# Tap products in pairs, another PE order in the mixer, and another order of the last FFN pair

## The diff under test

It has three parts. (1) `prod` gets the layout `[tap pair, token, 2]`: the two taps of a pair are neighbours in memory, a 32nd tap of zeros is set once, ScalarE makes 14 taps of every tile, GpSimd the other 17 in two instructions, VectorE none. The reduction runs over both dimensions of the taps. (2) PE's program order in the mixer: the mean of `conv` is one block of matmuls behind `out_b(0)` and `group_map(1)`, and no `out_b` is cut in halves. (3) In the last pair of the FFN the value copy is issued ahead of the wait for the taps, the low part of the last down weights comes behind the gate work of that pair, all of `down(PAIRS - 2)` ahead of the last turn, and the last down projection does all passes on the high weights before those on the low ones.

```diff
-ACT_TAPS = (10, 13, 13, 13)
-DVE_TAPS = (11, 0, 0, 0)
+ACT_TAPS = 14
+TAP_PAIRS = (TAPS + 1) // 2
...
-        with nc.sbuf_tensor("prod", [P, 2, TAPS, N1], F32) as prod:
+        with nc.sbuf_tensor("prod", [P, 2, TAP_PAIRS, N1, 2], F32) as prod:
...
+        def product(j, k):
+
+            return prod[:, j % 2, k // 2, :, k % 2]
...
+            for b in range(2):
+                nc.gpsimd.memset(product(b, TAPS), 0.0).then_inc(pad_made, 1)
...
-                tap_products(nc.gpsimd, j, pool_first(j), TAPS).then_inc(pool_product, 1)
+                row = u[:, j, :]
+                for first, last, parities in ((ACT_TAPS, TAPS - 1, 2), (TAPS - 1, TAPS, 1)):
+                    pairs = (last - first) // parities
+                    windows = bass.AP(tensor=row.tensor, offset=row.offset + first,
+                                      ap=[list(row.ap[0]), [parities, pairs], [1, parities], [1, N1]])
+                    w = col("conv_w", j * TAPS + first, last - first).rearrange("p (a b) -> p a b", b=parities)
+                    nc.gpsimd.tensor_tensor(
+                        prod[:, j % 2, first // 2:first // 2 + pairs, :, 0:parities].rearrange("p a t b -> p a b t"),
+                        windows, w.unsqueeze(3).broadcast_to([P, pairs, parities, N1]),
+                        ALU.mult).then_inc(pool_product, 1)
...
-                for k in range(ACT_TAPS[j]):
+                for k in range(ACT_TAPS):
...
+                if i == PAIRS - 1:
+                    value_copy(i)
                 act.wait_ge(taps_done, 2 * i + 2)
...
-                if i == PAIRS - 1:
-                    value_copy(i)
...
-                nc.vector.tensor_reduce(conv[:, j, :], prod[:, j % 2, :, :].rearrange("p k t -> p t k"), AXIS.X,
+                nc.vector.tensor_reduce(conv[:, j, :], prod[:, j % 2].rearrange("p a t b -> p t a b"), AXIS.XY,
                                         ALU.add).then_inc(conv_done, 1)
...
-            products(0)
-            gated(1)
-            tap_sum(0)
-            products(1)
-            gated(2)
-            tap_sum(1)
-            products(2)
-            gated(3)
-            tap_sum(2)
-            products(3)
-            tap_sum(3)
+            for j in range(1, CT):
+                gated(j)
+                tap_sum(j - 1)
+            tap_sum(CT - 1)
...
-                if i + 1 < PAIRS:
+                if i + 1 < PAIRS - 1:
                     lo_part("down", i + 1)
 
+
+            lo_part("down", PAIRS - 1)
...
             group_map(0)
+            out_b(0)
+            group_map(1)
             pe.wait_ge(made, 3)
             pe.wait_ge(b_copied, CT - 1)
-            pe.wait_ge(conv_done, CT - 1)
-            channel_mean(LN_MEAN_BANK, conv, range(CT - 1))
-            out_b(0, range(half))
-            group_map(1)
-            out_b(0, range(half, KT))
             pe.wait_ge(conv_done, CT)
-            channel_mean(LN_MEAN_BANK, conv, (CT - 1,)).then_inc(ln_mean_done, 1)
+            channel_mean(LN_MEAN_BANK, conv, range(CT)).then_inc(ln_mean_done, 1)
             out_b(1)
             group_map(2)
             pe.wait_ge(b_copied, CT)
             pe.wait_ge(csq_done, 2)
             channel_mean(LN_VAR_BANK, csq, range(CT)).then_inc(ln_var_done, 1)
-            out_b(2, range(half))
             group_map(3)
-            out_b(2, range(half, KT))
+            out_b(2)
             out_b(3)
...
+            def last_down():
+
+                g, w = down_operands(PAIRS - 1)
+                pe.wait_ge(unit_hi, SPLIT_OF["down", PAIRS - 1] + 1)
+                pe.wait_ge(gv_ready, PAIRS)
+                for h in range(2):
+                    for a in range(2):
+                        for part in g:
+                            nc.tensor.matmul(bank[DOWN_BANK[h]][:, :], part[:, a, :],
+                                             w[0][:, a, h * BANK:(h + 1) * BANK], start=False, stop=False,
+                                             skip_group_check=True)
+                pe.wait_ge(down_lo, PAIRS)
+                for h in range(2):
+                    for a in range(2):
+                        mm = nc.tensor.matmul(bank[DOWN_BANK[h]][:, :], g[0][:, a, :],
+                                              w[1][:, a, h * BANK:(h + 1) * BANK], start=False, stop=a == 1,
+                                              skip_group_check=True)
+                    mm.then_inc(sums_done, 1)
...
-            down(PAIRS - 2, DOWN_STEPS[:1])
+            down(PAIRS - 2)
             turn(PAIRS - 1)
-            down(PAIRS - 2, DOWN_STEPS[1:])
-            down(PAIRS - 1)
+            last_down()
```

More of the change, by code:

```diff
@@ L193, in hybrid_block @@
         act_product = sem("act_product")
-        dve_product = sem("dve_product")
+        pad_made = sem("pad_made")
         pool_product = sem("pool_product")
@@ L328, in _ @@
                                     base=0, pattern=[[-1, P]], channel_multiplier=1).then_inc(ident_made, 1)
+            for b in range(2):
+                nc.gpsimd.memset(product(b, TAPS), 0.0).then_inc(pad_made, 1)
             pool.wait_ge(table_loaded, 16)
             for j in range(CT):
-                if pool_first(j) == TAPS:
-                    continue
                 pool.wait_ge(u_done, j + 1)
@@ L408, in _ @@
                     act.wait_ge(conv_done, j - 1)
-                for k in range(ACT_TAPS[j]):
+                for k in range(ACT_TAPS):
                     if k == 0:
-                        nc.scalar.activation(prod[:, j % 2, k, :], u[:, j, k:k + N1], ACT.Identity,
+                        nc.scalar.activation(product(j, k), u[:, j, k:k + N1], ACT.Identity,
                                              scale=col("conv_w", j * TAPS + k),
@@ L414, in _ @@
                     else:
-                        nc.scalar.activation(prod[:, j % 2, k, :], u[:, j, k:k + N1], ACT.Copy,
+                        nc.scalar.activation(product(j, k), u[:, j, k:k + N1], ACT.Copy,
                                              scale=col("conv_w", j * TAPS + k)).then_inc(act_product, 1)
@@ L549, in gated @@
                                         ALU.mult).then_inc(u_done, 1)
[L551 to L554, removed]
             def tap_sum(j):
[L558 to L562, removed]
-                nc.vector.tensor_reduce(conv[:, j, :], prod[:, j % 2, :, :].rearrange("p k t -> p t k"), AXIS.X,
-                                        ALU.add).then_inc(conv_done, 1)
-            products(0)
-            gated(1)
-            tap_sum(0)
-            products(1)
-            gated(2)
-            tap_sum(1)
-            products(2)
-            gated(3)
-            tap_sum(2)
-            products(3)
-            tap_sum(3)
+                dve.wait_ge(pad_made, 2)
+                dve.wait_ge(act_product, ACT_TAPS * (j + 1))
+                dve.wait_ge(pool_product, 2 * (j + 1))
+                nc.vector.tensor_reduce(conv[:, j, :], prod[:, j % 2].rearrange("p a t b -> p t a b"), AXIS.XY,
+                                        ALU.add).then_inc(conv_done, 1)
+            for j in range(1, CT):
+                gated(j)
+                tap_sum(j - 1)
+            tap_sum(CT - 1)
             dve.wait_ge(ln_mean_done, 1)
@@ L839, in turn, with down_operands, down @@
                 mm.then_inc(turned, 1)
-            DOWN_STEPS = ((0, 0), (0, 1), (1, 0), (1, 1))
-            def down(i, steps=DOWN_STEPS):
+            def down_operands(i):
                 s = SPLIT_OF["down", i]
                 w = [part[:, s % SPLIT, :].rearrange("p (a n) -> p a n", a=2) for part in (w_hi, w_lo)]
+                return [g[:, i % 2] for g in (gv_hi, gv_lo)], w
+            def down(i):
+                g, w = down_operands(i)
                 pe.wait_ge(down_lo, i + 1)
@@ L848, in down @@
                 pe.wait_ge(gv_ready, i + 1)
[L849 to L856, removed]
+                for h in range(2):
+                    for a in range(2):
+                        mm = three_passes(bank[DOWN_BANK[h]][:, :], [part[:, a, :] for part in g],
+                                          [part[:, a, h * BANK:(h + 1) * BANK] for part in w], False, False)
@@ new lines, in down @@
+                mm.then_inc(down_used, 1)
+            def last_down():
[9 more added lines that the diff above has]
+                pe.wait_ge(down_lo, PAIRS)
+                for h in range(2):
+                    for a in range(2):
+                        mm = nc.tensor.matmul(bank[DOWN_BANK[h]][:, :], g[0][:, a, :],
+                                              w[1][:, a, h * BANK:(h + 1) * BANK], start=False, stop=a == 1,
+                                              skip_group_check=True)
+                    mm.then_inc(sums_done, 1)
```

## The program it belongs to

```python
def _conformer_conv_mixer(a_val, a_gate, conv_w, conv_b, ln_g, ln_b):
    h = a_val * jax.nn.sigmoid(a_gate)
    h = _causal_dwconv(h, conv_w, conv_b)          # 31 taps, 512 channels
    h = _layernorm(h, ln_g, ln_b)
    return jax.nn.silu(h)

h = _rmsnorm(x, norm_mix_g)
a_val, a_gate, b_in = jnp.split(h @ w_in, [D_CONV, 2 * D_CONV], axis=-1)
ya = _conformer_conv_mixer(a_val, a_gate, ...)
yb = _multiscale_pool_mixer(b_in, pool_w, pool_scale)   # four groups, windows 2, 4, 8, 16
x = x + jnp.concatenate([ya, yb], axis=-1) @ w_out
h = _rmsnorm(x, norm_ffn_g)
gate, val = jnp.split(h @ w_up, 2, axis=-1)             # 2816 channels each
gate = _causal_dwconv(gate, conv_f_w, conv_f_b)         # 3 taps
x = x + (jax.nn.silu(gate) * val) @ w_down
out = _rmsnorm(x, norm_final_g)
```

## Where the time went without the edit

| what | before |
|---|---|
| time, median of 3 runs | 190.22 us |
| the profiled execution's own time | 192.02 us |
| its span (slowest core; all cores 186.5 to 190.2) | 190.2 us |
| mean granted TensorE clock on that core | 0.925 |
| PE busy | 166.1 us (87%) |
| VectorE (DVE) busy | 131.9 us (69%) |
| ScalarE (ACT) busy | 94.7 us (50%) |
| GpSimd (POOL) busy | 25.5 us (13%) |
| moved by DMA | 47.40 MB, mean 249 GB/s |

### Profiler output for the unedited kernel

One profiled execution on the slowest core, in us unless ns is written; L12 is line 12 of the kernel. 1 busy time (PEld: TensorE's weight loads), 2 busy tenths in 40 slices (PEclk: granted clock), 3 DMA queues, 4 the chain that ended last, 5 costly groups with the idle time before them and its releaser, 6 DMA issues.

```text
span 190.2 us, 2990 instructions; the slowest of 8 cores (186.5 to 190.2 us)
## 1 busy us (share of the span) xinstructions
PE 166.1 (87%) x1164; PEld 157.1 (83%) x1164; DVE 131.9 (69%) x160; ACT 94.7 (50%) x169; POOL 25.5 (13%) x35
## 2 busy tenths in 40 slices
PE   7579999905589999899999999999999999994780
PEld 7379999905589999799999999989898989893650
DVE  0563599999933165689696969696969696978303
ACT  3232856294013859791637373737373737352420
POOL 3001956298600000000000000000000000000000
PEclk9859999995857999999999999999999999999588
DMA  6999999999999747999999999999999920000003
GB/s 149 152 390 315 327 336 333 314 351 329 338 339 346 224 186 210 265 303 322 281 284 314 338 339 319 339 336 324 357 329 327 339 98 0 3 0 0 0 0 110
DMA packets 7501, 47.40 MB, mean 249 GB/s; under 512 B 832, under 2 KB 1216, under 8 KB 2112
## 3 DMA queue, kind: packets, MB, share of 16 engines
q1 hardware_dynamic: 7488, 47.22, 77.3%
HBM read 46.69 MB, written 0.52 MB: 248 GB/s over the span
## 4 chain that ended last, share of the span: by engine, by line
DVE 29%; PE 23%; issue 23%; ACT 18%; DMA 5%; SPq 1%; DVEq 0%; ACTq 0%
DVE w_lo L599 14%; ACT w_hi L378 13%; DVE conv L563 9%; PE bank L751 7%; PE bank L707 6%; DMA ring<-units 5%; PE bank L812 4%; ACT taps L484 3%; DVE gate L634 2%; PE bank L806 2%; DVE taps L642 2%; ACT silu L493 2%; PE bank L743 1%; PE bank L863 1%; DVE y L681 1%
## 5 line engine op out<-in xcount | busy, mean ns | idle before, releaser
L599 DVE TENSOR_TENSOR w_lo<-ring,w_hi 128x2048 fp32r<-128x2048 f32 x22 | 49.5, 2286 | 4.5 <-ACT w_hi L378 4.5
L378 ACT ACTIVATE w_hi<-ring 128x2048 fp32r<-128x2048 f32 x22 | 41.7, 1896 | 0.0
L806 PE MATMUL bank<-xg,ring 128*128 128x130 f32 x352 | 41.4, 275 | 0.0
L806 PEld LDWEIGHTS bank<-xg,ring 128*128 128x128 f32 x352 | 40.4, 191 | 0.3 <-ACT xg L453 0.2
L484 ACT ACTIVATE taps<-gate,par 128x128 f32<-128x128 f32 x22 | 9.7, 487 | 43.7 <-DVE gate L634 43.7
L563 DVE TENSOR_REDUCE conv<-prod 128x130 f32<-128x4030 f32 x4 | 30.7, 7686 | 0.0
L812 PE MATMUL bank<-w_hi,x_hi 128*128 128x256 f32 x88 | 24.9, 283 | 1.3 <-DVE w_lo L599 1.3
L812 PE MATMUL bank<-w_hi,x_lo 128*128 128x256 f32 x88 | 24.6, 280 | 0.0
L812 PE MATMUL bank<-w_lo,x_hi 128*128 128x256 f32 x88 | 24.6, 279 | 0.0
L707 PE MATMUL bank<-xn,ring 128*128 128x160 f32 (+1 forms) x160 | 21.2, 294 | 0.0
L707 PEld LDWEIGHTS bank<-xn,ring 128*128 128x128 f32 x160 | 21.1, 190 | 0.0
(11 more groups left out here) (83 smaller groups left out, 163.7 us busy)
## 6 DMA issues: line engine op xcount, KB each, us to landing
ring<-units SPq DMA_DIRECT2D x42, 1024.0 KB, 13.8
ring<-units SPq DMA_DIRECT2D x2, 512.0 KB, 8.8
x<-x_t SPq DMA_DIRECT2D x2, 320.0 KB, 3.9
fin_g<-final_g SPq DMA_DIRECT2D x1, 512.0 KB, 10.2
pw<-pool_w SPq DMA_DIRECT2D x1, 256.0 KB, 21.1
out<-y SPq DMA_DIRECT2D x1, 256.0 KB, 2.2
out<-y SPq DMA_DIRECT2D x2, 128.0 KB, 2.1
par<-table SPq DMA_DIRECT2D x1, 159.0 KB, 5.1
```

Source lines behind the costliest of these rows:

```text
L378: nc.scalar.activation(w_hi[:, s % SPLIT, :], ring[:, n % RING, :], ACT.Copy).then_inc(unit_hi, 1)
L599: nc.vector.tensor_tensor(w_lo[:, s % SPLIT, :], ring[:, n % RING, :], w_hi[:, s % SPLIT, :].bitcast(F32), ALU.subtract).then_inc(value_lo ...
L806: mm = nc.tensor.matmul(pair_of(FGATE_BANK[i % 2], N1)[:, t, :], w[:, t, k, :], x1g[:, k, :], start=k == 0, stop=k == KT - 1)
```

## Expected

VectorE's tap sums were taken to set the mixer's pace, with PE's wait and half clock costing time at the end. 190.2 - 9.7 - 4.0 = 176.5 us, stated as 177.0 us; range 173.0 us to 184.0 us.

## On the chip

Run time went down by 7.7%.

The changed kernel takes 175.51 us (median of 4 runs) against 190.3 us; the ratio is 0.9231, with a 95% interval of 0.919 to 0.9271. It is faster by 7.7%, about 14.6 us. One of the four runs on either side (188.83 us and 200.26 us) was far slower than the other three, in the changed kernel with two cores at a mean granted clock of 0.86 to 0.87, and the ratio and the 14.6 us leave these two out.

The account below looks back on a forecast made before the run.

Parts of the forecast that it names:

- The sum's rate: VectorE's tap sums in the mixer: reading touching pairs costs 1.1 ns per element instead of 1.91 ns, 4.5 us a sum.
- The slower path: Pairs read no faster, sums take 8 us, the mixer loses 3.4 us, the tail gives nothing: 193.5 us; chance of slower 0.03.
- The cadence: Mixer tiles: from 7.9 us to some 5 us each, products limiting next; last sum ends near 43.4 us instead of 53.1 us.
- the step that failed: After the last tap sum: the norm, the output projection and the FFN move up by 9.7 us.
- The weights: Weight transfers still come in time, as they ended near 157 us and idled in the mixer.
- the 0.5 us allowed for transfers that bind: Whole kernel: 177.0 us said instead of the summed 176.5 us, as transfers may bind a little.
- The end: Last FFN pair: earlier gate work and value copy fill PE's wait of 3.4 us to 3.8 us; 4.0 us saved.
- The wait that remains: Kernel's end, after the turn at 175.6 us: PE still waits 1.1 us for the products.
- The base: Whole kernel before the change: 190.2 us, from which the savings of 9.7 us and 4.0 us were subtracted.

## Afterwards

### Why the prediction was right, and where its sizes were off

The main cause of the measured 14.6 us is the layout of the tap products. VectorE's sum over the taps used to step 520 bytes from one tap to the next and took 7686 ns for 4030 elements; with the two taps of a pair side by side it takes 4478 ns for 4160. When only the layout was put back into the changed kernel, a sum took 7974 ns and the whole kernel 190.8 us, the same as before the change (ratio 0.9996). That it is no more, though the new end stayed in, is because that kernel's last sum ends even later than before the change, at 55.89 us against 53.12 us. On the slowest cores of the profiles the sums end 10.67 us earlier; the work of PE right behind them is 2.56 us shorter, as its clock is no longer low after a long wait; and the new order of the kernel's end is worth 4.06 us.

**The sum's rate.** Forecast were 1.1 ns per element and 4.5 us a sum, by taking the difference between a strided sum and an unstrided subtraction for the cost of the stride. Measured: 1.08 ns and 4.48 us. This step was right. The slower path that the forecast named, sums of 8 us, a mixer 3.4 us longer and an end that gives nothing, would have been 193.6 us by its own terms (193.5 us stands there); with the old layout put back the sums took 7.97 us and the last ended 2.8 us later than before the change, but the end still gave its gain. The Trainium skill, in "SBUF — State Buffer", section "Door 1: The DMA port swizzle (why `[64,N]` ≈ `[32,N]`)", says that SBUF is read by lines of 16 bytes and that reads keep their full rate if at least two of them in a row fall into one line. The trace agrees: two elements of 4 bytes side by side were enough for 1.08 ns against 1.92 ns. Other steps between the taps were not run.

**The cadence.** Forecast were some 5 us a tile, with the products as the next limit, and a last sum that ends near 43.4 us, 9.7 us earlier. Measured: 4.90 us a tile, set by ScalarE's 14 products and sigmoid, and an end at 42.45 us, 10.67 us earlier on the slowest cores. The term was 1.0 us too small. Its own parts would have given less than 43.4 us: a first sum at 22.19 + 1 = 23.2 us, three more starts 5 us apart and a sum of 4.5 us end at 42.7 us. The sums started at 23.45, 28.35, 33.25 and 37.96 us; the last start follows by only 4.71 us, since no tile has to be gated ahead of it.

**Behind the last sum: the step that failed.** The prediction moved the norm, the output projection and the FFN up by exactly the 9.7 us of the sums, as a rigid block. The block got shorter as well, a term that the sum had at nothing. From the end of the last sum to the end of the first gate projection it took 19.84 us to 21.32 us before, depending on the core, and 18.76 us to 18.81 us after. Before, PE had stood still for 5.36 us ahead of the first pooling map and for 2.89 us until the last sum, and then ran at 1.2 GHz, at first, instead of 2.4 GHz (the granted clock on core 0 was 0.50 from 53 to 57 us); the mean granted clock in the stretch was 0.85 on the slowest core, and it is 1.00 now. That a low clock after such waits lengthens the stretch was shown in the changed kernel with the old layout: filling PE's waits with matmuls whose result nobody reads brought the stretch from 20.6 to 21.2 us down to 18.65 us, with the last sum as late as without them. PE's new program order has no part in the gain: with the old order put back alone, the stretch was 18.3 us on seven cores and the kernel took 174.9 us. The missing term is 1.1 us to 2.6 us, depending on the core.

**The weights.** Forecast was that they still come in time, and this was right. In the stretch behind the last sum the transfers ran at 343 GB/s and a share of 1.00, where they had moved 257 GB/s at 0.77 before, and PE's wait ahead of the value projections' matmuls is 1.3 us in all in both kernels. From the first gate projection to the last matmul the changed kernel takes 106.2 us, no more than with the old layout put back, where that work began 15.9 us later. So the 0.5 us allowed for transfers that bind did not come.

**The end.** Forecast was a gain of 4.0 us, by the value copy and the gate work that come earlier: 4.2 us up to the last matmul, and 0.2 us lost behind it. Measured were 4.06 us up to the last matmul and 0.2 us lost behind it on the slowest cores of the two profiles. With the old end put back alone, the kernel took 179.65 us, 4.1 us more than the changed kernel (3.1 us by the ratios to the kernel before, as the two ran on different chips). The forecast named the wait and the low clock without parting them. On the slowest core with the old end, 2.7 us are the granted clock after a wait of 3.35 us and 1.6 us the wait, as the kernel with the old end and that wait filled shows; on three of the eight cores the clock stayed high and cost nothing. The wait that remains was forecast at 1.1 us and is 1.47 us, and the clock stays at 2.4 GHz behind it. Start to start, a matmul of 512 columns takes 0.427 us at the low clock and 0.233 us at the high one. The Trainium skill, in "TensorE: Matmul & The Clock Gate", section "Wait — 56ns, not 53.3ns?", has 426.7 ns and 215.7 ns for back-to-back matmuls of that size; the trace agrees at the low clock, and at the high one the measured 0.233 us decides here.

**The base.** The forecast subtracted from 190.2 us, which was both the span of the profiled execution and nearly the median of the timed runs. That execution itself took 192.02 us, with a slowest core that had the long stretch and the worst clock at the end together. By spans the gain was 17.1 us, 3.4 us more than the 13.7 us of the sum; by timed runs it was 14.6 us. The forecast of 177.0 us lies only 1.5 us above the measured 175.51 us in part by luck: the terms were too small for the profiled execution, but that execution was itself nearly 2 us longer than the typical one, and so had more to lose.

### What to carry to other kernels

When a reduction runs over an axis with a wide stride, look at the time per element beside that of an unstrided instruction of the same engine and type; if it is near double, try two elements of the reduced axis side by side, which cost the writers nothing here. A wait of PE can cost more than its length: price the matmuls behind it at the low clock, and look at all cores for it, since not every core loses the clock and the slowest one sets the time. When one part of a change is put back and the old time returns, look where in the timeline it returns: here another part still gained 4 us, hidden by a loss elsewhere. And once the longest engine is relieved, look for the one right behind it: here ScalarE was only 0.2 us a tile away.

### What the runs showed of the hardware that was not expected

- The same wait of 3.35 us to 3.42 us of PE, in one execution of one program, (in the kernel with only the old end put back) left the clock high on three cores and lowered it on five, for 5 to 13 matmuls of 512 columns. This spread the spans from 173.9 us to 177.6 us. In the kernel with no such wait they lie between 171.1 us and 173.1 us.
- ScalarE and GpSimd write with 8 bytes from element to element as fast as without a gap: 3.92 us against 3.91 us for 13 products, and 4.04 us for 2210 elements in both layouts.
